# A Strassen-type kernel for a three-MLP stack: the last block of the last MLP by seven products, and running sums kept in PSUM

## What was changed

The fourth block of m2 joins FAST, so all four blocks of m2 go by seven products. x is transposed to rows of tokens (turn_x on TensorE, x_rows on ACT back into XT) during the in chunks of block 0 of m2, the sums of m2 are added straight onto it, and the output leaves in that form in eight stores of 128 tokens by 512 channels; the host puts it back in order. The transposes of the sums of m2, its ordinary out chunks and the ones-matmul of its wide norm (sums_wide) go.

In every FAST block of all three MLPs the products are taken in the order 0, 1, 2, 4, 3, 6, 5. Products 0, 2, 3, 5 accumulate in banks 2 and 3 (XB) without being cleared between them, products 4 and 6 in banks 6 and 7 (YB), and each state of a pair is read and added to one quarter of the result. So the six sums and their combination and scaling afterwards go. The reads by DVE move from the steps s = 2, 6, 8, 10, 12 of the loop over splits to s = 3, 7, 9, 11, 13. The blocks whose reads are done by DVE throughout are block 2 of m0, blocks 1 and 2 of m1, and blocks 0 to 3 of m2; in block 1 of m0 and block 0 of m1 ACT does the reads of products 0, 2, 4 and 5.

```diff
@@ -41,11 +41,16 @@
 SIDE = [("qb", n) for n in range(4)] + [("kb", n) for n in range(4)] + [("ga", n) for n in range(8)]
 
 
-FAST = (("m0", 1), ("m0", 2), ("m1", 0), ("m1", 1), ("m1", 2), ("m2", 0), ("m2", 1), ("m2", 2))
+FAST = (("m0", 1), ("m0", 2), ("m1", 0), ("m1", 1), ("m1", 2), ("m2", 0), ("m2", 1), ("m2", 2), ("m2", 3))
 FF = (0, 4, 1, 5, 2, 6, 3, 7)
 PRODUCTS = (("A11", "B11"), ("A12", "B21"), ("S2", "T2"), ("S3", "T3"), ("S1", "T1"), ("A22", "T4"), ("S4", "B22"))
-PBANKS = ((2, 3), (0, 1), (6, 7), (2, 3), (6, 7), (2, 3), (6, 7))
-READ = {0: 0, 2: 1, 3: 2, 4: 3, 5: 4, 6: 5}
+ORDER = (0, 1, 2, 4, 3, 6, 5)
+XB, YB, KB2 = (2, 3), (6, 7), (0, 1)
+PBANKS = {0: XB, 1: KB2, 2: XB, 4: YB, 3: XB, 6: YB, 5: XB}
+FRESH = (0, 4)
+XREAD, YREAD = {0: 0, 2: 1, 3: 2, 5: 3}, {4: 0, 6: 1}
+QUARTER = {0: (0, 0), 1: (0, 0), 2: (0, 1), 4: (1, 1), 3: (1, 1), 6: (0, 1), 5: (1, 0)}
+BEFORE_READ = {2: 6, 3: 4, 4: 3, 6: 2, 0: 0, 5: 5}
 
 
 def chunk_plan():
...
@@ -73,8 +78,11 @@
                 continue
             ins = [ins[n] for n in FF]
             q = [(tag + "b", 10 * b + m) for m in range(10)]
-            early = [(tag + "b", 10 * b + m) for m in range(10, 16)] if (tag, b + 1) in FAST else []
-            out += ins[:3] + ([] if (tag, b - 1) in FAST else q[:6]) + ins[3:] + q[6:] + early
+            early = [(tag + "b", 10 * b + m) for m in range(10, 14)] if (tag, b + 1) in FAST else []
+            if (tag, b - 1) in FAST:
+                out += ins[:2] + q[4:6] + ins[2:] + q[6:] + early
+            else:
+                out += ins[:3] + q[:6] + ins[3:] + q[6:] + early
         return out
 
     plan += mlp("m0")
...
@@ -139,7 +147,7 @@
         out.append(key)
         tag, blk = key[0][:2], key[1] // 8
         if key[0][2:] == "i" and (tag, blk) in FAST and key[1] % 8 == FF[7]:
-            out += [(tag + "p", 14 * blk + n) for n in range(14)]
+            out += [(tag + "p", 14 * blk + 2 * p + c) for p in ORDER for c in range(2)]
     return out
...
@@ -475,14 +500,15 @@
                     e.wait_ge(sem["ss"], 1)
                 dst, there, _ = raw(key)
                 e.dma_start(dst, W[i]).then_inc(sem[there], 16)
-            for k in range(KT - 1):
-                e.wait_ge(sem["mlp_x"], count_x("m2", 24 + k))
-                e.dma_start(OUT[:, S * k:S * k + S], XT[:, k, :]).then_inc(sem["d_out"], 16)
-            for half in range(2):
-                e.wait_ge(sem["mlp_x"], count_x("m2", 31) + half)
-                q0 = 256 * half
-                e.dma_start(OUT[:, S * 7 + q0:S * 7 + q0 + 256], XT[:, 7, q0:q0 + 256]).then_inc(sem["d_out"], 16)
-            e.wait_ge(sem["d_out"], 16 * (KT + 1))
+            for p in (1, 3, 6, 5):
+                row, col = QUARTER[p]
+                for tt in range(2):
+                    name, value = kept_done("m2", tt) if p == 1 else read_done(("m2", 3), p, tt)
+                    e.wait_ge(sem[name], value)
+                    at = 256 * row + 128 * tt
+                    e.dma_start(blocks(OUT, 8)[:, 4 * col:4 * col + 4, at:at + 128],
+                                part_of("m2", row, col, tt)).then_inc(sem["d_out"], 16)
+            e.wait_ge(sem["d_out"], 16 * 8)
...
@@ -813,35 +824,48 @@
             def product(tag, blk, p):
 
-                lows, reads = count_lo(tag, 8 * blk) - 1, count_x(tag, 8 * blk) - 1
+                lows = count_lo(tag, 8 * blk) - 1
                 name, banks = PRODUCTS[p][0], PBANKS[p]
-                kept, pair_done = p == 1, {"A11": 1, "A12": 2, "S2": 4, "S3": 3, "S1": 3, "A22": 2, "S4": 4}[name]
-                first, last = not kept or (tag, blk - 1) not in FAST, not kept or (tag, blk + 1) not in FAST
+                pair_done = {"A11": 1, "A12": 2, "S2": 4, "S3": 3, "S1": 3, "A22": 2, "S4": 4}[name]
+                kept = p == 1
+                opens = (tag, blk - 1) not in FAST if kept else p in FRESH
+                ends = (tag, blk + 1) not in FAST if kept else True
+                chain = not kept
                 for c in range(2):
                     n = split_of(tag, blk, p, c)
                     s = n % NHL
                     e.wait_ge(sem["w_lo"], n + 1)
                     e.wait_ge(sem["mlp_lo"], lows + 4 * (2 * c + 1) + pair_done)
                     for tt, b in enumerate(banks):
-                        if c == 0 and first:
+                        if c == 0 and (opens or not kept):
                             open_bank(b)
                         for kk in range(2):
                             k = 2 * c + kk
                             at_t = slice(128 * tt, 128 * tt + 128)
                             h1, l1 = combo(name, True, k)[:, at_t], combo(name, False, k)[:, at_t]
                             wh, wl = WH[:, s, 512 * kk:512 * kk + 512], WL[:, s, 512 * kk:512 * kk + 512]
-                            e.matmul(ps(b), h1, wh, start=first and k == 0, stop=False)
-                            e.matmul(ps(b), h1, wl, start=False, stop=False)
-                            t = e.matmul(ps(b), l1, wh, start=False, stop=last and k == 3)
+                            e.matmul(ps(b), h1, wh, start=opens and k == 0, stop=False, skip_group_check=chain)
+                            e.matmul(ps(b), h1, wl, start=False, stop=False, skip_group_check=chain)
+                            t = e.matmul(ps(b), l1, wh, start=False, stop=ends and k == 3, skip_group_check=chain)
                         if tt == 1:
                             t.then_inc(sem["mm"])
                         elif c == 1:
                             t.then_inc(sem["pt"])
                 for tt, b in enumerate(banks):
                     if not kept:
-                        free[b] = (("mlp_x", reads + 2 * READ[p] + tt + 1),)
-                    elif last:
-                        free[b] = (("comb", 8 * FTAGS.index(tag) + 2 + tt),)
+                        free[b] = (read_done((tag, blk), p, tt),)
+                    elif ends:
+                        free[b] = (kept_done(tag, tt),)
+
+            def turn_x(ks):
+
+                for k in ks:
+                    b = (2, 3, 6, 7)[k % 4]
+                    open_bank(b)
+                    for tt in range(4):
+                        t = e.transpose(ps(b, 128 * tt, 128 * tt + 128), XT[:, k, 128 * tt:128 * tt + 128], ident)
+                    t.then_inc(sem["ytr"])
+                    free[b] = (("yx", 8 * FTAGS.index("m2") + k + 1),)
 
             def fast_block(tag, blk, x, ready, norm):
                 def job(c):
...
@@ -849,28 +873,31 @@
                 def mid():
                     token_norm(tag, norm)
-                    sums_wide(norm)
+                    if (tag, 3) not in FAST:
+                        sums_wide(norm)
 
                 for c in range(8):
                     if blk == 0 and c == 0:
                         gemm([job(0), job(1)], x, ready, mid, 3)
                     elif blk or c > 1:
                         gemm([job(c)], x)
-                for p in range(7):
+                    if (tag, blk) == ("m2", 0) and c in (4, 6):
+                        turn_x(range(0, 4) if c == 4 else range(4, 8))
+                for p in ORDER:
                     product(tag, blk, p)
 
             def turn_sum(tag, ks):
 
-                if tag == "m0":
-                    e.wait_ge(sem["comb"], 6 if ks[0] == 0 else 8)
-                else:
-                    e.wait_ge(sem["ysc"], 8 * STAGS.index(tag) + (4 if ks[0] == 0 else 8))
+                last = max(f for f in FAST if f[0] == tag)
+                for p in (1, 5) if ks[0] == 0 else (3, 6):
+                    name, value = kept_done(tag, 1) if p == 1 else read_done(last, p, 1)
+                    e.wait_ge(sem[name], value)
                 for k in ks:
                     b = (2, 3, 6, 7)[k % 4]
                     open_bank(b)
                     for tt in range(4):
-                        at = 512 * (tt % 2) + 128 * (k % 4)
-                        t = e.transpose(ps(b, 128 * tt, 128 * tt + 128), SUMS[tt // 2][k // 4][:, at:at + 128], ident)
+                        y = part_of(tag, tt // 2, k // 4, tt % 2)[:, k % 4, :]
+                        t = e.transpose(ps(b, 128 * tt, 128 * tt + 128), y, ident)
                     t.then_inc(sem["ytr"])
                     free[b] = (("yx", 8 * FTAGS.index(tag) + k + 1),)
...
@@ -1428,29 +1452,41 @@
                         e.activation(combo("S31", True, k), TMP[:, 2, :], ACT.Copy).then_inc(sem["mlp_hi"])
                         e.wait_ge(sem["hs"], 16 * at + 4 * k + 4)
                         e.activation(combo("S24", True, k), TMP[:, 3, :], ACT.Copy).then_inc(sem["mlp_hi"])
-                    if blk == 0 and c == 1:
+                    if blk == 0 and c == 1 and (tag, 3) not in FAST:
                         sqrt_wide(norm)
+                    if (tag, blk) == ("m2", 0) and c in (5, 7):
+                        x_rows(range(0, 4) if c == 5 else range(4, 8))
+                first = (tag, blk - 1) not in FAST and tag != "m2"
```

(151 more changed lines are left out.)

## What the kernel has to compute

```python
def _sqrelu_mlp(h, w1, w2):
    return jnp.square(jax.nn.relu(h @ w1)) @ w2     # w1: 1024 x 4096, w2: 4096 x 1024
...
        h = _rmsnorm(x, mlp_norm_g[layer])
        x = x + _sqrelu_mlp(h, mlp_w1[layer], mlp_w2[layer])
```

## The kernel as it stood

| what | value |
|---|---|
| time, median of 3 runs | 1780.49 us (1779.63 to 1780.93) |
| span of the profiled execution (its own time) | 1779.1 us |
| PE busy | 1760.5 us, 99% of the span |
| PE weight loads busy | 1447.3 us, 81% |
| DVE busy | 1153.6 us, 65% |
| ACT busy | 874.0 us, 49% |
| chain of work that ended last | PE 99%, DVE 1% |
| PE busy between 1395 and 1745 us of the span | 350 of 350 us, granted clock 1.00 |
| mean DMA traffic | 115 GB/s |

### Profiler output for the unedited kernel

How to read it: one execution, slowest core, us unless ns; L and a number is a source line. 1 busy time by engine, 2 the same in 40 slices (tenths; PEclk the granted TensorE clock), 3 DMA queues, 4 the chain that set the end, 5 groups by cost and what they waited for, 6 DMA issues and landing times.

```text
span 1779.1 us, 21395 instructions
## 1 busy us (share of the span) xinstructions
PE 1760.5 (99%) x8308; PEld 1447.3 (81%) x8308; DVE 1153.6 (65%) x1692; ACT 874.0 (49%) x1360; POOL 19.5 (1%) x47
## 2 busy tenths in 40 slices
PE   6999999999999999999999999999999999999999
PEld 4787788888888888887888888888888888888887
DVE  8487636673657766678566667765746657676853
ACT  4455633451655334367455636344556455545441
POOL 0100000000000000000000000000000000000000
PEclk9999999999999999999999999999999999999999
DMA  8366544134141324211324241223221242332222
GB/s 336 120 194 204 170 159 147 64 117 166 61 166 48 106 83 145 92 48 61 137 100 144 69 161 52 98 92 107 95 83 48 83 154 97 134 125 96 77 89 83
DMA packets 57349, 205.19 MB, mean 115 GB/s; under 512 B 6673, under 2 KB 7185, under 8 KB 57250
## 3 DMA queue, kind: packets, MB, share of 16 engines
q1 hardware_dynamic: 54576, 196.11, 32.0%
q0 software_dynamic: 2384, 7.51, 1.6%
q10 hardware_dynamic: 290, 0.22, 0.0%
HBM read 201.67 MB, written 2.14 MB: 115 GB/s over the span
## 4 chain that ended last, share of the span: by engine, by line
PE 99%; DVE 1%; ACT 0%; DMA 0%; issue 0%; DVEq 0%
PE ps L497 22%; PE ps L499 22%; PE ps L498 22%; PE ps L834 6%; PE ps L833 6%; PE ps L835 6%; PE ps L548 2%; PE ps L550 2%; PE ps L549 2%; PE ps L1082 1%; PE ps L647 1%; PE ps L873 1%; PE ps L968 1%; PE ps L1013 1%; PE ps L728 1%; PE ps L999 0%
## 5 line engine op out<-in xcount | busy, mean ns | idle before, releaser
L497 PE MATMUL ps<-R0h,WH 128*128 128x512 f32 x1248 | 493.1, 395 | 3.5 <-DVE R0l L1832 3.5
L499 PE MATMUL ps<-R0h,WL 128*128 128x512 f32 x1248 | 487.6, 391 | 0.0
L498 PE MATMUL ps<-R0l,WH 128*128 128x512 f32 x1248 | 487.3, 390 | 0.0
L1775 DVE TENSOR_TENSOR WL<-RAW,WH 128x1024 fp32r<-128x1024 f32 x282 | 344.1, 1222 | 182.3 <-ACT WH L1213 178.2
L1213 ACT ACTIVATE WH<-RAW 128x1024 fp32r<-128x1024 f32 x282 | 297.2, 1054 | 193.5 <-PE ps L499 73.1
L497 PEld LDWEIGHTS ps<-R0h,WH 128*128 128x128 f32 x1248 | 235.1, 188 | 55.8 <-DVE R0l L1832 3.9
L499 PEld LDWEIGHTS ps<-R0h,WL 128*128 128x128 f32 x1248 | 234.9, 188 | 49.2
L498 PEld LDWEIGHTS ps<-R0l,WH 128*128 128x128 f32 x1248 | 235.2, 188 | 48.3 <-issue 0.7
L497 PE MATMUL ps<-R1h,WH 128*128 128x512 f32 x464 | 181.4, 391 | 0.0
L499 PE MATMUL ps<-R1h,WL 128*128 128x512 f32 x464 | 180.7, 390 | 0.0
L498 PE MATMUL ps<-R1l,WH 128*128 128x512 f32 x464 | 180.7, 389 | 0.0
(11 more groups left out here) (354 smaller groups left out, 2334.7 us busy)
## 6 DMA issues: line engine op xcount, KB each, us to landing
RAW<-in_W SPq DMA_DIRECT2D x314, 512.0 KB, 3.3
ARENA<-in_W SPq DMA_DIRECT2D x44, 512.0 KB, 6.5
CSB<-in_W SPq DMA_DIRECT2D x8, 512.0 KB, 4.4
XT<-in_X SPq DMA_DIRECT2D x4, 512.0 KB, 7.9
ARENA<-bias_scratch POOLq DMA_DIRECT2D x8, 256.0 KB, 4.4
XT<-in_X POOLq DMA_DIRECT2D x8, 256.0 KB, 3.8
out_x<-XT SPq DMA_DIRECT2D x7, 256.0 KB, 2.0
ARENA<-bias_scratch POOLq DMA_DIRECT2D x8, 128.0 KB, 3.7
```

The source lines that it names most:

```text
L497: e.matmul(ps(b), wh, hi, start=first, stop=False)
L498: e.matmul(ps(b), wh, lo, start=False, stop=False)
L499: return e.matmul(ps(b), wl, hi, start=False, stop=last)
L1775: e.tensor_tensor(wl, src, r32(wh), ALU.subtract).then_inc(sem["w_lo"])
```

## Forecast, written ahead of the run

TensorE was taken to set the time, having no idle time in m2. The terms summed as 1780.5 - 6.1 + 13.5 + 4.7 + 0.7 = 1793.3 us; predicted 1793 us, range 1783 to 1800.

## Timing with the edit

New time over old: 1.0136, so slower.

The changed kernel takes 1804.47 us (median of 4 runs, 1802.93 to 1805.34) against 1780.66 us: ratio 1.0136, 95% interval 1.0123 to 1.0148, so 23.8 us slower. Its profiled execution spans 1802.3 us (before: 1779.1).

What follows compares the result with a forecast made beforehand.

Steps and rivals of the forecast that it cites:

- Direction, place and number of the waits: Slower, chance 0.89; bank waits at products 2, 3, 6, 5 of seven DVE-read blocks, once in two ACT-read blocks: 30.
- The size of one wait: TensorE's wait for an XB bank behind a late DVE read: 0.4 to 0.5 us each, 13.5 us in all.
- The chain up to the start of the read: ACT's part of a split starts at 1582.13, DVE's part follows, the first of two reads starts at 1584.37.
- half of a row of two reads: First of DVE's two reads ends 0.64 us after it starts, 2.9 us after ACT's part of the split starts.
- The copies of x ahead of the first product of the last MLP: Block 0 of m2: x_rows empties banks 2 and 3 late, product 0 starts at 1488.4 not 1483.68: 4.7 us.
- The gain: Block 3 of m2: seven products replace eight chunks, about 5.5 us less; with the small savings 6.1 us less.
- two small things: The ones-matmul and the halved last chunk of m2, removed: 0.6 us together, an estimate.
- The piece at the end: Program end: last addition of 512 columns instead of 256, and a store twice as large: 0.7 us more.

## Afterwards

### Why the prediction was wrong in size and right in its mechanisms

**The main cause.** The kernel became 23.8 us slower because DVE's reads of the PSUM bank pairs were moved behind a later split of the weights, that for the second half of the next product that uses the same pair. That split can start only when a slot is freed in the middle of the product between, so the read ends after that next product wants the pair, and TensorE waits, 30 times in the program. With the reads put back by one step, and DVE's additions of weights and its read of the kept pair with them, the changed kernel took 1781.5 us and not 1804.5: 23.0 us. That it is the reads is read from the trace: ahead of each of the 30 late reads DVE had been idle for at least 0.36 us before the split, so the additions did not hold it up. The kernel before, with only these places in DVE's order moved the other way, took 1794.6 and not 1780.3, with 15 waits.

The wait itself cannot be left out: by the Trainium skill, page "PSUM — Partial Sum Buffer", section "PSUM bank collisions raise a hardware error", TensorE's write and VectorE's read of one bank at the same time raise an error, and the reader mostly gets wrong data. No run here tried it; the way out is to read earlier.

**Direction, place and number of the waits: right.** The prediction counted four waits in each of the seven blocks that DVE reads throughout and one in each of the two blocks that ACT mostly reads, 30. The trace after has 16 + 9 + 5 = 30, on just those products. Seven of them, those of product 2, need the shared pair as well as the late read: the kernel before, where product 2 has a pair of its own, showed no such wait with the later places. With the reads early the sharing cost nothing. A schedule without any idle TensorE time can be read for this: DVE's chain for a read (ACT's part of a split, DVE's part, the read) had slack, and the move took a half product (2.72 us) off it.

**The size of one wait: the step that failed.** It was put at 0.4 to 0.5 us, 13.5 us in all. It is 0.74 us (0.72 to 0.75 in m1 and m2, 0.66 to 0.69 in m0), and 23.0 us go when the reads are put back: this term was 9.5 us too small. The chain up to the start of the read was right: 2.24 us from the start of ACT's part of the split to the first read, before and after. The step that failed is what follows, where the prediction let TensorE go on as soon as half of a row of two reads was over, 0.64 us after the first read began. The first matmul is issued 0.89 us after it. Reads overlap a little in such a row, one alone of the new kind (scaled and added) shows as 0.75, and 0.14 more pass until TensorE issues. Then the second matmul comes 0.31 and not 0.23 behind the first, 0.08 more. The prediction's own terms gave 0.40 (free after 3.15 us, wanted after 2.75); with 0.25 and 0.08 they give 0.73. Errors of a quarter of a microsecond weigh where they stand thirty times.

**The copies of x ahead of the first product of the last MLP: cause right, size too small.** Product 0 was said to start 4.7 us late, since ACT empties its banks only behind its work on the last in chunk; it was issued 4.96 us after the matmul ahead and not 0.23, that is 4.73 late. But ten matmuls behind it ran at a granted clock of 0.50, 0.43 us apart, which costs about 2.2 us more and was not in the sum. With these copies moved ahead the kernel took 6.6 us less, with the reads late (1804.5 to 1797.9) or early (1781.5 to 1774.9), and the clock stayed at 1.00. The timeline gives 6.9; the 0.3 between lies within the spread of the runs. The Trainium skill, page "TensorE: Matmul & The Clock Gate", section "Wait — 56ns, not 53.3ns?", gives 426.7 ns from start to start for 512 columns at the lower clock, and the trace agrees (0.43); for the full clock it gives 215.7 ns, where the trace has 0.227 us, and the sums here go by the trace.

**The gain: right, by two small misses that offset each other.** 24 matmuls fewer at 0.227 us, and 0.6 for two small things, less 0.7 at the end of the program, was to give -5.4 us. With both waits gone the changed kernel takes 1774.9 us against 1780.3: -5.4. The piece at the end was a little larger than said, 1.0 and not 0.7: from the last matmul's issue to the end of the span 2.9 us before and 3.9 after, with a last store of 256 KB in pieces of 512 B and not of 128 KB. What went was larger too: from the first product of block 2 of m1 to the last matmul the kernel with both waits gone takes 670.3 us and the kernel before 676.9, so 6.6 and not 6.1. No run splits that between the 24 matmuls and the two small things.

Sum of what was measured: -5.4 + 23.0 + 6.6 = 24.2 us, against 23.8 from before to after; the 0.4 between is the kernel before itself, at 1780.7 beside the changed kernel and at 1780.3 beside the later runs. Predicted were -5.4 + 13.5 + 4.7 = 12.8. The range ended at 1800: the 9.5 us missing from the bank waits are enough to carry 1793.3 past it, the 1.9 missing from the copies of x would not have been.

### What to carry to other kernels

In an engine's in-order program, a read that frees a PSUM bank belongs ahead of any split or copy that waits for a later event of TensorE: one step too late took 2.7 us of slack here, came out as about 0.74 us thirty times, and turned a gain of 5.4 us into a loss. Price such a wait from issue to issue, with the signal behind the freeing operation (0.14 us) and the slower restart (0.08 us), and add what a lower granted clock costs after a long stand (4.7 us here became 6.6). Work that TensorE needs next goes into idle time that the other engine has ahead of it (ACT was idle for 3.9 us just before its last in chunk of block 0).

### What the runs showed of the hardware that was not expected

- After 4.6 us without a matmul the granted clock was 0.50, the 1.2 GHz level, for the next ten matmuls (0.43 us apart), and then back at 1.00. The 30 short waits, about 0.5 us idle each, did not lower it: with the copies moved ahead and all 30 still there, the mean granted clock of the whole span was 1.000.
- Accumulating on in a pair of banks that was just read, without clearing it, cost nothing that the trace shows: with the reads early it is 38.01 us for seven products, the same to 0.01 as with a clear each time.
